# Gate and up products of the feed-forward stages over 512 columns, with their halves summed outside TensorE

## The diff under test

For the pairs j = 2 to 10 of both blocks, the products of a high weight tile with the high and with the low tokens are one instruction over 2 x 256 columns. Its two halves lie in one PSUM bank, and a unit takes two banks, one for each 128 hidden columns; the low weight tile's product is added to the first half. ScalarE copies the second halves to SBUF (`copy_part`) and VectorE adds them to the first (`sums`), ahead of the gate's scaling and of the product with up. TensorE's waits before the gate and up units change with the banks. The semaphore `f_sc` becomes `f_step`, which also counts the sums.

```diff
@@ -177,6 +177,7 @@
         w_hi, w_lo = split_mem[:, 0:2, 0:UNIT], split_mem[:, 0:2, UNIT:2 * UNIT]
         x_hi = x_raw[:, 0:DC * T].rearrange("p (k t) -> p k t", k=DC)
         x_lo = x_raw[:, DC * T:2 * DC * T].rearrange("p (k t) -> p k t", k=DC)
+        x_both = x_raw.rearrange("p (a k t) -> p a k t", a=2, k=DC)
         ada_rows = ring_tail[:, UNIT:UNIT + 512]
         cbias = ring_tail[:, UNIT + 512:UNIT + 1024].rearrange("p (h t n) -> p h t n", h=HEADS, t=2)
         vw_tok = ring_tail[:, UNIT + 1024:2 * UNIT].rearrange("p (k t) -> p k t", k=4)
@@ -251,6 +252,7 @@
 
         f_silu = at(0, 2, 512)
         f_hid = at(4, 2, 512)
+        f_part = [at(12, 512), at(14, 512)]
 
         bias = at(8, HEADS, T)
         kv_raw = at(24, 4, 2, T)
@@ -981,14 +984,31 @@
 
                 base, acc = f * PAIRS, ACC[(N_POSTF0, N_POSTF1)[f]]
 
+                def wide_T(U, bank, r):
+
+                    n = SPLIT_NO[U]
+                    hi, lo = parts_of(U)
+                    for b in range(2):
+                        for k in range(8):
+                            if b == 0 and k % 4 == 0:
+                                pe.wait_ge(lo_ready, r * 12 + (2 * n + k // 4 + 1))
+                            pe.matmul(ps[:, bank + b, :].rearrange("p (a t) -> p a t", a=2), hi[:, k, b * P:b * P + P],
+                                      x_both[:, :, k, :], start=k == 0, stop=k == 7, skip_group_check=True)
+                            mm = pe.matmul(ps[:, bank + b, 0:T], lo[:, k, b * P:b * P + P], x_hi[:, k, :], start=False,
+                                           stop=k == 7, skip_group_check=True)
+                    mm.then_inc(used, 1)
+
                 def gu(U, j, r=0):
 
-                    if j >= 2:
-                        pe.wait_ge(f_gate, r * 2 + (base + j - 1))
-                    col_T(U, gate_bank(f, j), r)
-                    if j >= 2:
-                        pe.wait_ge(f_hidden, r * 2 + (base + j - 1))
-                    col_T(U + 1, gate_bank(f, j) + 1, r)
+                    if j < 2:
+                        col_T(U, gate_bank(f, j), r)
+                        col_T(U + 1, gate_bank(f, j) + 1, r)
+                        return
+                    pe.wait_ge(f_gate, r * 2 + (base + j))
+                    pe.wait_ge(f_hidden, r * 2 + (base + j - 1))
+                    wide_T(U, gate_bank(f, 0), r)
+                    pe.wait_ge(f_hidden, r * 2 + (base + j))
+                    wide_T(U + 1, gate_bank(f, 1), r)
 
                 def o(U, j, r=0, first=False):
                     pe.wait_ge(flo_ready, r * 2 + (f * (PAIRS - 1) + j + 1))
@@ -1689,10 +1709,21 @@
                         taken(act, out_unit(f, j - 1), r)
                     act.activation(f_hi, hidden_of(j), ACT.Copy).then_inc(fhi_ready, 1)
 
+                def copy_part(j, up, r=0):
+
+                    b = gate_bank(f, up)
+                    taken(act, gate_unit(f, j) + up, r)
+                    act.activation(f_part[up].rearrange("p (c t) -> p c t", c=2), ps[:, b:b + 2, T:2 * T],
+                                   ACT.Copy).then_inc(f_copy, 1)
+
                 def silu_and_split(j, r=0):
 
                     split_hi(act, out_unit(f, j - 1), r)
+                    if j >= 2:
+                        copy_part(j, 0, r)
                     silu(j, r)
+                    if j >= 2:
+                        copy_part(j, 1, r)
                     split_hi(act, gate_unit(f, j + 1), r)
                     split_hi(act, gate_unit(f, j + 1) + 1, r)
                     hidden_hi(j, r)
@@ -1712,7 +1743,9 @@
                     silu_and_split(2, i)
                     silu_and_split(3, i)
                 split_hi(act, out_unit(f, 9))
+                copy_part(10, 0)
                 silu(10)
+                copy_part(10, 1)
                 split_hi(act, out_unit(f, 10))
                 act.wait_ge(f_hidden, base + 11)
                 pair_hi(act, 0, hidden_of(10))
@@ -2210,19 +2243,39 @@
                 def halves(v):
                     return v.rearrange("p (c t) -> p c t", c=2)
 
+                def step(j):
+                    return f * (3 * PAIRS - 4) + (j + 1 if j < 2 else 3 * j - 3)
+
+                def sums(j, r, up, dst):
+
+                    b = gate_bank(f, up)
+                    dve.wait_ge(f_copy, r * 4 + (f * 2 * (PAIRS - 2) + 2 * (j - 2) + up + 1))
+                    dve.tensor_tensor(halves(dst), halves(f_part[up]), ps[:, b:b + 2, 0:T], ALU.add).then_inc(f_step, 1)
+                    dve.wait_ge(f_step, r * 6 + (step(j) + 2 * up))
+
                 def gate(j, r=0):
                     taken(dve, gate_unit(f, j), r)
+                    if j >= 2:
+                        sums(j, r, 0, f_silu[:, j % 2, :])
+                        dve.tensor_tensor(halves(f_silu[:, j % 2, :]), halves(f_silu[:, j % 2, :]), two(rs[:]),
+                                          ALU.mult).then_inc(f_gate, 1)
+                        return
                     dve.tensor_tensor(halves(f_silu[:, j % 2, :]), halves(ps[:, gate_bank(f, j), :]), two(rs[:]),
                                       ALU.mult).then_inc(f_gate, 1)
 
                 def silu_scale(j, r=0):
                     dve.wait_ge(f_act, r * 2 + (base + j + 1))
                     dve.tensor_tensor(halves(f_silu[:, j % 2, :]), halves(f_silu[:, j % 2, :]), two(rs[:]),
-                                      ALU.mult).then_inc(f_sc, 1)
+                                      ALU.mult).then_inc(f_step, 1)
 
                 def hidden(j, r=0):
-                    dve.wait_ge(f_sc, r * 2 + (base + j + 1))
+                    dve.wait_ge(f_step, r * 6 + (step(j) + (1 if j >= 2 else 0)))
                     taken(dve, gate_unit(f, j) + 1, r)
+                    if j >= 2:
+                        sums(j, r, 1, f_hid[:, j % 2, :])
+                        dve.tensor_tensor(f_hid[:, j % 2, :], f_silu[:, j % 2, :], f_hid[:, j % 2, :],
+                                          ALU.mult).then_inc(f_hidden, 1)
+                        return
                     dve.tensor_tensor(f_hid[:, j % 2, :], f_silu[:, j % 2, :], ps[:, gate_bank(f, j) + 1, :],
                                       ALU.mult).then_inc(f_hidden, 1)
 
```

More of the change, by code:

```diff
@@ L365, in program @@
         f_gate = sem("f_gate")
-        f_sc = sem("f_sc")
+        f_step = sem("f_step")
         vn_ev = sem("vn_ev")
@@ L447, in program @@
         pick_set = sem("pick_set")
+        f_copy = sem("gate_and_up_parts")
         last_half = sem("expert_last_half_landed")
```

## What the kernel has to compute

```python
normed = rms_norm(h, ffn_norm_pre[layer])
h = h + rms_norm(swiglu_ffn(normed, ffn_w_in[layer], ffn_w_out[layer]), ffn_norm_post[layer])
# swiglu_ffn: (silu(x @ w_gate) * (x @ w_up)) @ w_out
```

## Where the time went without the edit

| what | value |
|---|---|
| median of 3 runs | 1990.42 us (1990.08 to 1993.66) |
| the profiled execution's own time | 1991.59 us |
| its span | 1989.7 us |
| TensorE (PE) busy | 1602.6 us, 81% |
| VectorE (DVE) busy | 754.0 us, 38% |
| ScalarE (ACT) busy | 557.0 us, 28% |
| mean granted TensorE clock | 0.912 |
| 360 to 380 us (in the first feed-forward block), granted clock | 1.00 |

### One profiled run, no edit

How to read it: one execution, slowest core, us unless ns; L and a number is a source line. 1 busy time by engine, 2 the same in 40 slices (tenths; PEclk the granted TensorE clock), 3 DMA queues, 4 the chain that set the end, 5 groups by cost and what they waited for, 6 DMA issues and landing times.

```text
span 1989.7 us, 26400 instructions
## 1 busy us (share of the span) xinstructions
PE 1602.6 (81%) x11487; PEld 1134.6 (57%) x11487; DVE 754.0 (38%) x1094; ACT 557.0 (28%) x878; POOL 114.2 (6%) x100
## 2 busy tenths in 40 slices
PE   7999999999899999999999855566655565555556
PEld 7899999998679999897798311111111111111112
DVE  6766766675648555668655100000000000000000
ACT  4454544354754344436653000000000000000001
POOL 1011000000313000002300000000000000000000
PEclk9999999999999999999999977777788778778788
DMA  9844596648175555353278999999999999999997
GB/s 353 306 170 168 129 317 253 223 159 274 55 264 191 196 184 169 127 171 106 86 275 342 422 431 431 431 432 432 431 430 431 431 432 431 432 432 431 431 431 310
DMA packets 121642, 604.31 MB, mean 304 GB/s; under 512 B 5341, under 2 KB 83350, under 8 KB 100681
## 3 DMA queue, kind: packets, MB, share of 16 engines
q1 hardware_dynamic: 112576, 587.22, 74.0%
q10 hardware_dynamic: 7832, 11.26, 1.9%
q0 software_dynamic: 1136, 4.40, 1.5%
HBM read 595.52 MB, written 4.20 MB: 301 GB/s over the span
## 4 chain that ended last, share of the span: by engine, by line
PE 55%; DMA 38%; DVE 4%; ACT 1%; issue 1%; POOL 0%; DVEq 0%; ACTq 0%
DMA _expert_slots_and_tokens<-in_experts 38%; PE ps L783 19%; PE ps L852 13%; PE ps L1480 4%; PE ps L837 3%; PE ps L1299 2%; PE ps L1514 2%; PE ps L805 2%; DVE split_operands L660 1%; PE ps L1062 1%; PE ps L1332 1%; PE ps L1439 1%; PE ps L1322 1%; ACT split_operands L652 1%; PE ps L749 0%
## 5 line engine op out<-in xcount | busy, mean ns | idle before, releaser
L783 PE MATMUL ps<-split_operands 128*128 128x256 f32 x3360 | 412.2, 284 | 3.1 <-DVE split_operands L660 1.9
L660 DVE TENSOR_TENSOR split_operands<-dense_ring_and_tables,split_operands 128x1024 fp32r<-128x1024 f32 x282 | 343.4, 1259 | 182.3 <-ACT split_operands L652 182.0
L783 PEld LDWEIGHTS ps<-split_operands 128*128 128x128 f32 x3360 | 406.4, 192 | 6.2 <-issue 3.3
L652 ACT ACTIVATE split_operands<-dense_ring_and_tables 128x1024 fp32r<-128x1024 f32 x284 | 284.6, 1050 | 302.9 <-PE ps L783 156.4
L2735 DVE TENSOR_TENSOR arena<-arena,ps 128x512 f32<-128x512 f32 x16 | 11.0, 687 | 568.1 <-PE ps L1480 568.1
L2004 ACT ACTIVATE arena<-ps 128x512 f32<-128x512 f32 x16 | 9.6, 597 | 568.2 <-PE ps L1480 568.2
L852 PE MATMUL ps<-split_operands 128*128 128x256 f32 x1248 | 152.1, 284 | 2.7 <-DVE split_operands L690 2.7
L852 PEld LDWEIGHTS ps<-split_operands 128*128 128x128 f32 x1248 | 150.3, 192 | 4.7 <-DVE split_operands L690 3.5
L852 PE MATMUL ps<-hidden_split,split_operands 128*128 128x256 f32 x960 | 118.8, 283 | 1.7 <-issue 0.9
L852 PEld LDWEIGHTS ps<-hidden_split,split_operands 128*128 128x128 f32 x960 | 116.7, 192 | 2.1 <-issue 1.1
L1480 PE MATMUL ps<-_expert_slots_and_tokens,arena 128*32 128x512 f32 x400 | 70.0, 864 | 58.0 <-DMA _expert_slots_and_tokens<-in_experts 58.0
(11 more groups left out here) (361 smaller groups left out, 1780.8 us busy)
## 6 DMA issues: line engine op xcount, KB each, us to landing
dense_ring_and_tables<-in_experts SPq DMA_DIRECT2D x36, 4096.0 KB, 43.2
_expert_slots_and_tokens<-in_experts SPq DMA_DIRECT2D x35, 4096.0 KB, 43.1
arena<-in_experts SPq DMA_DIRECT2D x17, 4096.0 KB, 43.1
dense_ring_and_tables<-in_ffn_units SPq DMA_DIRECT2D x33, 1024.0 KB, 4.9
dense_ring_and_tables<-in_ret_w_in SPq DMA_DIRECT2D x23, 1024.0 KB, 8.7
dense_ring_and_tables<-in_ffn_w_in SPq DMA_DIRECT2D x22, 1024.0 KB, 5.1
dense_ring_and_tables<-in_w_in SPq DMA_DIRECT2D x22, 1024.0 KB, 5.1
dense_ring_and_tables<-in_w_ada SPq DMA_DIRECT2D x12, 1024.0 KB, 7.2
```

The costliest lines, as they stand in the source:

```text
L652: act.activation(w_hi[:, n % 2, c], ring[U % RING][:, c], ACT.Copy).then_inc(hi_ready, 1)
L660: dve.tensor_tensor(w_lo[:, n % 2, c], ring[U % RING][:, c], w_hi[:, n % 2, c], ALU.subtract).then_inc(lo_ready, 1)
L783: mm = pe.matmul(ps[:, bank, b * T:b * T + T], left, right, start=k == 0 and i == 0, stop=k == 7 and i == 2)
```

## A guess before measuring

TensorE was taken to bound the dense blocks, shifting everything behind them. Per pair, a 1.3 us wait less 0.4 gained gave +0.9, or +16 us over 18 pairs: 2006 us, range 1999 to 2015.

## Timing with the edit

Change in run time: +1.0%.

The changed kernel takes 2012.9 us (median of 4 runs, 2007.9 to 2013.6) against 1990.3 us for the kernel before (4 runs too): the ratio is 1.0103, with a 95% interval from 1.0091 to 1.0115. It is slower by 22.7 us. The profiled execution took 2013.6 us and its span is 2011.8 us, 22.1 us above the span before.

What follows compares the result with a forecast made beforehand.

Steps and rivals of the forecast that it cites:

- the chain: Feed-forward pairs, from gate done to the output unit's low split: ready at 6.65 us with hand-overs, against 3.5 before.
- the up half's copy and sum: Feed-forward pairs: the up half has the whole output unit for its copy and sum and costs nothing.
- the wait per pair: Before each output unit: TensorE stands 1.3 us; less 0.4 this gives +0.9 per pair, +16 us over 18 pairs.
- The gain: Gate and up units on TensorE: wide products at 228 ns against 240 save 0.2 us per unit, 7 us over 36.
- The strongest way to the other side: Output unit's low split in time, copy slipping in earlier: only TensorE's 7 us left, 1983 us; held unlikely.

## Looking back

### Why the forecast was right in direction and range, and short in size

**The main cause.** TensorE set the pace in these stages, and the change took 0.21 us from it for each pair j (a gate, an up and an output unit), 18 of them in all. But it put a copy by ScalarE, a sum and a scaling by VectorE ahead of the output unit's low split in VectorE's queue, and so made TensorE wait 0.9 us per pair for that split. With only the order of VectorE's queue changed, and all the added work kept, the kernel took 1992.7 us instead of 2012.9: putting the low split first won back 20 of the 22.7 us. By the traces about 17 of these 20 are the waits of the pairs; the rest is the gap of 1.7 us at the head of the first block and the stretch at the lower clock in the third, which no run ties to the order. With the products narrow again and the order left, it took 2011.9 us: the wide products had no part in the loss.

**Right: the chain.** The forecast counted from the end of the gate unit to the end of the output unit's low split: high split 2.0, copy to 2.6, sum and scaling to 4.2, low split to 6.55 us. The trace has the copy's end at 2.5, the scaling's at 4.0 and the low split's at 6.3 us. It also said that the up half's copy and sum would cost nothing; this holds in the undisturbed pairs: their only waits are before the output unit, and without any copies and sums a pair took the same 17.07 us as with them moved out of the way.

**A little too large: the wait per pair.** It was forecast at 1.3 us and was 0.88. The low split came 0.3 us earlier, and the up unit took 5.64 us instead of 5.56, since the wide product took 235 ns between the narrow ones and not 228. After the wait the output unit lasts 5.86 us to the next unit's start instead of 5.76. Together a pair lost 0.76 us in the first block and 0.69 in most of the second, against a forecast of 0.9: 13 us over 18 pairs, not 16.

**The gain was too large as well.** Seven us were forecast for TensorE alone, 0.2 per unit. The traces give 0.21 per pair, 3.8 us in all; by medians it is 2.6 us, 1985.2 with the low split first against 1987.8 for the kernel before, both with GpSimd's work beside the second block cut to almost nothing. Before any wait, the forecast thus gave TensorE 0.4 us per pair where it gained 0.2, and this offset part of the wait that was put 0.4 us too long; both are in the 0.76 above.

**The step that was missing: the sum left out who else slows VectorE.** The forecast added durations seen in an undisturbed pair and multiplied by 18. Beside GpSimd's work at the head of the second block the scaling took 1.90 us for 0.69 and the low split 6.19 for 2.36, and TensorE stood 5.7 us, with 2.6 us more at the lower clock behind it. Before the change the same neighbour cost 2.3 us in all, because only the scaling stood ahead of the low split in VectorE's queue, and it read PSUM and kept its 0.69 us: the low split was slowed too, to 5.33 us, but began 1.1 us after the gate was done and not 5.1. After the change it cost 7.5. These are 5.2 us without a term in the forecast. With GpSimd's operations cut short, which leaves the context tokens mostly unnormalised, the changed kernel took 2002.6 us, 10.3 less, of which 7.6 lie in the second block; the kernel before gained 3.1 (1987.8 against 1990.9), of which 2.3 lie there.

In the profiled run of the changed kernel the rest is a stretch of 2.8 us at the lower clock in the third block, and 0.8 us more in a gap at the head of the first block in which TensorE waited for no other engine. The packets of the queue that loads instructions bear on the gap, without proving its cause. In the three traces with a gap (0.9, 1.7 and 2.0 us) one packet of 16 KB started at 254.2, 254.8 and 255.8 us, and the gap ended 1.3 to 1.5 us after the packet did; in the five without one, it started at 259.5 to 260.6 us. No run isolates the gap or the stretch; each is absent from some of the traces, and the changed kernel's own runs spread over 5.8 us. So some 9 of the 22 us had no term in the sum. That the time still lay in the range, near its upper end (2012.9 of 1999 to 2015), was in part the room that the range had and the wait that was put too long.

**The strongest way to the other side** was that the low split would come in time and leave only TensorE's gain, 1983 us. With the low split put first it did come in time, and even then the kernel was not faster (1992.7 against 1990.0 us), because the slowed VectorE was late with the next gate unit instead. The order does not cure that: beside GpSimd the two pairs cost 7.8 us more than undisturbed ones even so, and only 2.4 with the copies and sums left out. Only with GpSimd's operations cut short too did the kernel fall to 1985.2 us. No kernel that does all of the work came out clearly faster than the kernel before.

### What to carry to other kernels

When work is moved from the engine that sets the pace to helpers, add up the helper's queue from the event that starts it to the thing that the first engine waits for next, in the order of the queue; a helper that is 38% busy can still be late by 0.9 us each time. Put what the pacing engine needs next first in the queue, and what only has to be done by the next round behind it. Then look for the stretches in which the helper itself is slowed, since slack that was there before may have been what hid them, and an input moved from PSUM to SBUF can make an operation one of those that are slowed.

### What the runs showed of the hardware

- VectorE beside GpSimd: an operation with both inputs in SBUF went from 0.69 to 1.90 us, while the sum, which reads one input from PSUM, kept its 0.69 us beside the same GpSimd operations. The Trainium skill ("SBUF — State Buffer", section "Who interferes with whom") says that a VectorE instruction with two SBUF inputs contends with a GpSimd instruction that reads SBUF, and one with at most one SBUF input, outside the two-port modes, does not; the trace agrees with its 1.90 and 0.69 us. The change had turned two operations from the second kind, reading PSUM, into the first: beside GpSimd the gate's scaling went from 0.69 us before to 1.90 and the product with up from 0.69 to 1.37.
- A product over 512 columns cost 235 ns between products over 256 columns, which cost 117 ns each; the units of 256-column products alone go at 120 ns each. Doubling the width saved 2% of a unit (5.64 against 5.76 us).
- After waits of 5.7 and 4.2 us TensorE ran nearly all of the next 7 us at 1.2 GHz (granted clock 0.55 and 0.58). After the waits of 0.9 us in other pairs of the changed kernel the granted clock stayed at 1.00 (300 to 400 us).
